# Attention stage of a two-layer streaming encoder: order of keys, values and scores, the side rows' norm, and where weight units are split

## The diff under test

Units of the output product and their places in the order of loads stay as they are. What changes:

- On VectorE the side rows' first statistics (`norm_half(1, 1, 0)`) go between the two low halves of the own rows' norm, and the rest of that norm ahead of the splits for the queries. On TensorE both halves of the side rows' turn come after the first unit of `qb 1, 0` instead of the third.
- TensorE makes `keys 0`, then the last quarter of `qb 1`, then scores 0 and 1, then values 0; and values 1 after the turn of batch 0 and of the second queries. Values 1 get a PSUM bank of their own (6), free once the logits of batch 0 have been read.
- More weight units are split before the batches (`rows1` 2+2, `out` 2, `queries` 3, 1, 2, `keys 0` 1), fewer among them.
- Low halves of three output units (`ob` 2, 3 and 4 in their order) are made by VectorE instead of GpSimd.
- The two extra raw buffers, which lie in the side rows' memory, begin with unit `("ob", 1, 2)` instead of `("ob", 0, 1)`.

```diff
     panel(("qb", 1, 0), [("qb", 1, k) for k in range(3)])
-    for name in [("values", 0), ("keys", 0), ("keys", 1)]:
+    panel(("keys", 0), [("kv", k) for k in range(4)])
+    panel(("qb", 1, 1), [("qb", 1, 3)])
+    for name in [("values", 0), ("keys", 1), ("values", 1)]:
         panel(name, [("kv", k) for k in range(4)])
-    panel(("qb", 1, 1), [("qb", 1, 3)])
-    panel(("values", 1), [("kv", k) for k in range(4)])
...
-RAW_STAGES = [(0, RAW), (UNIT_NO[WEIGHTS[N_MIXER]], RAW_EXTRA), (UNIT_NO[("ob", 0, 1)], RAW_SIDE),
+RAW_STAGES = [(0, RAW), (UNIT_NO[WEIGHTS[N_MIXER]], RAW_EXTRA), (UNIT_NO[("ob", 1, 2)], RAW_SIDE),
...
-POOL_ATTENTION = [1, 1, 0, 0, 1, 1, 1, 1, 1, 1, 1, 1]
+POOL_ATTENTION = [1, 1, 0, 0, 1, 1, 0, 0, 0, 1, 1, 1]
...
     for n in range(2):
-        points.append((("rows1", n), DONE[("out", 0, FG - 1, 1)], 1))
-    after(("out", 0, FG - 1, 1), 1)
+        points.append((("rows1", n), DONE[("out", 0, FG - 1, 1)], 2))
+    after(("out", 0, FG - 1, 1), 2)
     for n in range(3):
-        points.append((("queries", n), DONE[("qb", 0)], [1, 5, 0][n]))
-    after(("qb", 1, 0), 2)
+        points.append((("queries", n), DONE[("qb", 1, 0)], [3, 1, 2][n]))
+    after(("keys", 0), 1)
     for b in range(BATCHES):
-        points.append((("batch", b), DONE[("values", 1)], [2, 1, 2, 1][b]))
+        points.append((("batch", b), DONE[("values", 1)], [2, 0, 1, 1][b]))
...
                 split_hi(act, ("rows1", 0))
+                split_hi(act, ("rows1", 1))
                 norm_scalar(act, 1, 0, ACC[0])
...
                 split_lo(dve, ("rows1", 0))
-                norm_split_vector(dve, 1, 0, ACC[0], lambda: split_lo(dve, ("rows1", 1)))
-                split_lo(dve, ("out", 0, FG - 1, 1))
+                norm_split_half(dve, 1, 0, ACC[0], 0)
+                norm_half(dve, 1, 1, 0)
+                norm_split_half(dve, 1, 0, ACC[0], 1)
...
+        VT = [2, 6]
...
-                to = bank[2][0:n, 2 * P * t:2 * P * (t + 1)]
+                if t == 1:
+
+                    pe.wait_ge(a_lg, 1)
+                to = bank[VT[t]][0:n, 0:2 * P]
...
             product(pe, ("qb", 1, 0), XH[0][:, 0:6], XL[0][:, 0:6], P, bank[1][:, :], True, False,
-                    between={1: lambda: q_turn(0), 3: lambda: norm_tensor(pe, 1, 1, ACC[1])})
-            values_of(0)
+                    between={1: lambda: (q_turn(0), norm_tensor(pe, 1, 1, ACC[1]))})
             pe.wait_ge(n_lo[1], 4)
             keys(0)
+            product(pe, ("qb", 1, 1), XH[0][:, 6:], XL[0][:, 6:], P, bank[1][:, :], False, True)
             scores(0)
             scores(1)
+            values_of(0)
             keys(1)
-            product(pe, ("qb", 1, 1), XH[0][:, 6:], XL[0][:, 6:], P, bank[1][:, :], False, True)
-            values_of(1)
             turn(0)
             pe.wait_ge(a_kev, 2)
             q_turn(1)
+            values_of(1)
             turn(1)
...
-            norm_stats(dve, 1, 1)
-            split_lo(dve, ("queries", 0))
+            norm_half(dve, 1, 1, 1)
+            norm_total(dve, 1, 1)
             norm_rows(dve, 1, 1)
+            split_lo(dve, ("out", 0, FG - 1, 1))
+            norm_split_vector(dve, 1, 1, ACC[1])
             split_lo(dve, ("queries", 1))
             split_lo(dve, ("queries", 2))
-            norm_split_vector(dve, 1, 1, ACC[1])
             dve.wait_ge(a_sk, 1)
             dve.wait_ge(a_bfm, 2)
             logits(0)
-            split_lo(dve, ("qb", 1, 0))
             logits(1)
```

More of the change, by code:

```diff
@@ L1968, in values_of @@
                 act.wait_ge(gemm, DONE[("values", t)])
-                nc.scalar.activation(VV[t][0:n, :], bank[2][0:n, 2 * P * t:2 * P * (t + 1)], ACT.Copy).then_inc(a_vev, 1)
+                nc.scalar.activation(VV[t][0:n, :], bank[VT[t]][0:n, 0:2 * P], ACT.Copy).then_inc(a_vev, 1)
             def exps(b):
@@ L1993, in attended @@
                 nc.scalar.activation(YH[0][:, 2 * b:2 * b + 2, :], src, ACT.Copy).then_inc(a_ohi, 1)
-            split_hi(act, ("rows1", 1))
             split_hi(act, ("out", 0, FG - 1, 1))
@@ L2000, in attn_scalar @@
             split_hi(act, ("queries", 1))
-            split_hi(act, ("queries", 2))
+            norm_scalar(act, 1, 1, ACC[1])
             queries_turned(0)
@@ L2006, in attn_scalar @@
             m.then_inc(a_snk, 1)
-            norm_scalar(act, 1, 1, ACC[1])
-            values_of(0)
+            split_hi(act, ("queries", 2))
             keys(0)
-            split_hi(act, ("qb", 1, 0))
+            split_hi(act, ("keys", 0))
             exps(0)
@@ L2188, in later_gpsimd @@
             ffn_splits(0)
-            split_pool(pool, ("out", 0, FG - 1, 1))
-            split_pool(pool, ("queries", 0))
+            split_pool(pool, ("rows1", 1))
             norm_gpsimd(pool, 1, 1)
             rows_ready(pool, 1, 1)
-            split_pool(pool, ("queries", 1))
+            split_pool(pool, ("queries", 0))
             rows(2)
             rows_used(1)
-            split_pool(pool, ("queries", 2))
-            split_pool(pool, ("qb", 1, 0))
+            split_pool(pool, ("keys", 0))
             split_pool(pool, ("batch", 0))
```

## What the kernel has to compute

```python
for layer in range(DEPTH):                       # DEPTH = 2, N_A = 1
    if layer < N_A:
        mix = hgrn2_mixer(h, w_in_a[layer], ...)
    else:
        mix = swa_sink_mixer(h, w_q_b[j], k_sh, v_sh, sinks_b[j], w_out_b[j], bias_meta, bias_band, band_mask)
    h = layer_norm(ALPHA * h + mix, ln_gain[layer, 0], ln_bias[layer, 0])
    h = layer_norm(ALPHA * h + swiglu(h, w_ffn_in[layer], w_ffn_out[layer]), ln_gain[layer, 1], ln_bias[layer, 1])
    if layer == N_A - 1:
        k_flat, v_flat = jnp.split(h @ w_kv, 2, axis=-1)
# swa_sink_mixer: q = x @ w_q; logits = q k^T + bias (a band of 16 meta tokens, the previous chunk of 64 and the own one);
# softmax with a learned sink in the denominator; o = p v; return o @ w_out
```

## The kernel as it stood

| | |
|---|---|
| median of 3 timed runs | 683.18 us (681.71 to 721.86) |
| the profiled execution | 679.32 us |
| its span on the slowest core (core 3) | 677.7 us |
| the other cores' spans | 667.7 to 676.6 us |
| mean granted TensorE clock, core 3 / core 2 / the others | 0.968 / 0.969 / 0.995 to 0.998 |
| PE busy | 663.0 us (98%) |
| DVE, ACT, POOL busy | 463.3 (68%), 358.9 (53%), 121.5 (18%) |

### Its profile

One profiled execution on the slowest core, in us unless ns is written; L12 is line 12 of the kernel. 1 busy time (PEld: TensorE's weight loads), 2 busy tenths in 40 slices (PEclk: granted clock), 3 DMA queues, 4 the chain that ended last, 5 costly groups with the idle time before them and its releaser, 6 DMA issues.

```text
span 677.7 us, 10974 instructions; the slowest of 8 cores (667.7 to 677.7 us)
## 1 busy us (share of the span) xinstructions
PE 663.0 (98%) x3464; PEld 552.8 (82%) x3464; DVE 463.3 (68%) x635; ACT 358.9 (53%) x522; POOL 121.5 (18%) x91
## 2 busy tenths in 40 slices
PE   8999999999999999999999999999999999999995
PEld 6898878888988888887777988899978778888884
DVE  4643577772933658767974777777676769887785
ACT  4742475545441666646523555554345685576661
POOL 0205520000452500003404000000008540000000
PEclk9999999999999999999999999999999999888887
DMA  8972499934631512248656997787723969999960
GB/s 239 263 200 93 142 176 104 205 98 125 197 115 52 178 50 63 94 156 267 211 194 189 271 290 223 226 254 211 215 90 106 285 232 230 346 332 319 344 228 32
DMA packets 35735, 129.54 MB, mean 191 GB/s; under 512 B 4080, under 2 KB 4288, under 8 KB 35680
## 3 DMA queue, kind: packets, MB, share of 16 engines
q1 hardware_dynamic: 32256, 116.73, 55.3%
q0 software_dynamic: 3008, 11.62, 9.3%
q10 hardware_dynamic: 416, 0.50, 0.3%
HBM read 124.50 MB, written 4.33 MB: 190 GB/s over the span
## 4 chain that ended last, share of the span: by engine, by line
PE 89%; DVE 4%; DMA 3%; issue 2%; ACT 1%; POOL 0%; DVEq 0%; SPq 0%; ACTq 0%; POOLq 0%
PE bank L591 15%; PE bank L593 15%; PE bank L592 15%; PE bank L1478 9%; PE bank L1581 5%; PE bank L1582 5%; PE bank L1583 5%; PE bank L1479 4%; PE bank L728 4%; PE bank L729 2%; PE bank L671 2%; PE bank L824 2%; DMA raw<-in_weights 1%; DMA side_raw<-in_weights 1%; DVE WL L562 1%
## 5 line engine op out<-in xcount | busy, mean ns | idle before, releaser
L562 DVE TENSOR_TENSOR WL<-raw,WH 128x1024 fp32r<-128x1024 f32 x134 | 163.9, 1272 | 47.9 <-ACT WH L553 47.8
L553 ACT ACTIVATE WH<-raw 128x1024 fp32r<-128x1024 f32 x146 | 145.8, 1050 | 16.8 <-DMA raw<-in_weights 14.0
L591 PE MATMUL bank<-WH,XRH 128*128 128x512 f32 x224 | 90.0, 402 | 0.0
L592 PE MATMUL bank<-WL,XRH 128*128 128x512 f32 x224 | 88.8, 396 | 0.0
L593 PE MATMUL bank<-WH,XRL 128*128 128x512 f32 x224 | 88.7, 396 | 0.0
L1478 PE MATMUL bank<-XB,WH 128*128 128x416 f32 x288 | 87.3, 368 | 0.0
L591 PE MATMUL bank<-WH,XB 128*128 128x512 f32 (+1 forms) x200 | 83.8, 419 | 1.2 <-DVE WL L562 0.9
L593 PE MATMUL bank<-WH,XB 128*128 128x512 f32 (+1 forms) x200 | 81.8, 409 | 0.0
L592 PE MATMUL bank<-WL,XB 128*128 128x512 f32 (+1 forms) x200 | 81.7, 409 | 0.0
L562 DVE TENSOR_TENSOR XRL<-raw,XRH 128x1024 fp32r<-128x1024 f32 x28 | 39.3, 1408 | 60.8 <-ACT XRH L553 60.8
L1479 PE MATMUL bank<-XB,WL 128*128 128x208 f32 x288 | 74.3, 258 | 0.0
(11 more groups left out here) (239 smaller groups left out, 1218.2 us busy)
## 6 DMA issues: line engine op xcount, KB each, us to landing
raw<-in_weights SPq DMA_DIRECT2D x146, 512.0 KB, 6.4
raw<-in_hist SPq DMA_DIRECT2D x28, 512.0 KB, 5.5
raw_late<-in_weights SPq DMA_DIRECT2D x18, 512.0 KB, 17.8
bias_raw<-in_weights SPq DMA_DIRECT2D x12, 512.0 KB, 19.1
bias_scratch<-AO POOLq DMA_DIRECT2D x1, 3712.0 KB, 41.3
out_raw<-in_weights SPq DMA_DIRECT2D x6, 512.0 KB, 18.3
R<-in_weights SPq DMA_DIRECT2D x5, 512.0 KB, 18.9
side_raw<-in_weights SPq DMA_DIRECT2D x5, 512.0 KB, 19.1
```

The lines of the kernel that those rows point to most:

```text
L553: nc.scalar.activation(hi, raw_of(u), ACT.Copy).then_inc(hi_done, 1)
L562: nc.vector.tensor_tensor(lo, raw_of(u), hi.bitcast(F32), ALU.subtract)\
L591: nc.tensor.matmul(to, sh, wh, start=one, stop=False)
L592: nc.tensor.matmul(to, sh, wl, start=False, stop=False)
```

## Forecast, written ahead of the run

TensorE was taken to bound the attention stage and nearly the whole span. Its three waits summed to 1.8 us; with a few tenths perhaps returning, 1.6 us came off: 683.2 - 1.6 = 681.6 us, range 677.5 to 685.0 us.

## On the chip

New time over old: 1.0029, so close to no change.

The changed kernel took 683.99 us (median of 20 runs), the kernel before 682.24 us (20 runs): ratio 1.0029, 95% interval 1.0020 to 1.0038. It is slower, by 0.29% or about 2.0 us (0.0029 x 682.24), which is far inside 2%. The forecast was 1.6 us faster. All ratios compare fast executions alone; in the others the cores of a die ran at a lower clock, so a ratio can differ from that of the two medians. The profiled execution took 682.72 us.

The account below looks back on a forecast made before the run.

Parts of the forecast that it names:

- all three of TensorE's short waits in the attention stage: Slowest core: 0.8 us before first scores, 0.4 us before batch 0's turn, 0.6 us before batch 1's; together 1.8 us.
- TensorE bounds the stage, and its three waits are what there is to gain: Attention stage: TensorE bounds it, idle for others only 1.8 us, 0.3% of the time; 1.6 us taken off.
- The keys' copy is hidden: Before the first scores: the last quarter of the queries between keys and scores hides the copy; the wait was 0.8 us.
- Softmax has more matmuls beneath it: Batch 0's softmax: scores come ahead of values 0 and keys 1, giving it more matmuls beneath; no separate size given.
- The load into the side rows' memory: Before batch 0's exponentials: this 7.14 us load ends no later than before and is no longer ahead of them.
- fall into a part where it waited: Low halves moved to VectorE land where it waited; from 530 us it was busy 5.97 of 10 us.
- The first queries: put at nothing: First queries: no wait there among the forecast's three; only a few tenths as new waits from the earlier norm.
- The wait before the turn of batch 1: Before batch 1's turn: 0.6 us for a copy of batch 0's turned rows, to be covered by values 1.
- The way to a slower time that I named: Queries and keys: late side rows' norm and splits ahead of ScalarE's copies make TensorE wait 2 to 3 us; 684.5 us.
- The clock behind the stage, unaltered: Behind the attention stage: granted clock 0.83 and near it from 570 us, 1.00 before; the change alters nothing in this.

## Afterwards

### Why the prediction was wrong

The prediction was 681.6 us, 1.6 us under the kernel before, because all three of TensorE's short waits in the attention stage were to go. The kernel became slower, ratio 1.0029 (1.0020 to 1.0038), about 2.0 us. Its 683.99 us do lie in the range that I gave, 677.5 to 685.0 us; the direction and its reason were wrong. It started from 683.2 us, a median of three runs; over 20 runs the kernel before took 682.24 us.

**The main cause.** The change put more weight splits into the in-order queues of VectorE and ScalarE ahead of the steps that TensorE waits for, and on VectorE the last three of these splits lasted 2.6 to 3.1 us each on the slowest core instead of 1.2 us, as they took turns with GpSimd's subtractions. TensorE's waits in the stage rose from 1.64 to 3.58 us a core, by 1.94 us; on the two cores whose clock was alike in both profiles the waits rose by 2.1 and 1.7 us and the spans by 1.8 us each. With only the third stage of splits moved behind the keys' copy and the softmax, matmuls in the new order, the ratio was 1.0000 (0.9987 to 1.0014), where the changed kernel had 1.0037 (1.0021 to 1.0052) on another chip. With, besides, only one low half instead of two ahead of the first half of the norm of a core's own rows, it was 0.9980 (0.9967 to 0.9993), beside that 1.0037 on the same chip: 3.5 us (679.08 - 675.57) from the places of a few splits and of one half of the side rows' norm. All the rest of the change is in that kernel too, so the loss doesn't come from it.

A second cost came behind the waits on some cores. On cores 0 and 6 TensorE's clock was at its lower level for some us after a wait of 1.8 us, which is an estimated 1.4 us of work on core 0 (2 us at 0.50 and 2 us at 0.79 instead of 1.00). On another chip five of eight cores had such a stretch. How much of the 2.0 us it makes was not measured; it goes with the waits, and with the third stage of splits moved no core had such a stretch between 500 and 560 us.

Step by step:

- *TensorE bounds the stage, and its three waits are what there is to gain: right.* They were 1.8 us on the slowest core. With both of the edits just named the kernel took 1.0 us off the whole (676.61 - 675.57), less than my 1.6 us, as waits of 0.8 us a core were left.
- *"The keys' copy is hidden": wrong.* The last quarter of the queries does stand between keys and scores, 1.4 us of work. But on ScalarE the copy stands behind a high half that waited up to 3.09 us for its load. TensorE waited up to 2.0 us there, against 0.8 us before. I looked at the cover on TensorE and not at what stood ahead of the copy in ScalarE's queue. With the splits moved behind the copy the wait was gone on every core.
- *"Softmax has more matmuls beneath it": wrong.* From the end of the scores to batch 0's turn there were keys 1, the last quarter of the queries and values 1, some 7.1 us by the timeline; now there are values 0 and keys 1, some 5.8 us. That is enough if the logits start with the scores: the wait before that turn was then 0.2 us on six of eight cores. It isn't if they start 2 us later: the wait was 0.5 to 2.0 us.
- *The load into the side rows' memory, no longer ahead of batch 0's exponentials: right, but worth nothing.* It landed at 526.1 and 527.7 us on cores 0 and 3, before at 528.4 us on core 3. The exponentials now waited for VectorE's maxima of the logits instead, 3.79 us on core 0.
- *The moved low halves "fall into a part where it waited": this step failed most.* The figure that I gave for it, 5.97 of 10 us busy, is of the stretch from 530 us, mostly behind the logits; the three landed at 518 to 527 us, ahead of them. VectorE had been idle there too, 5.02 us before the logits, but I put the cost of the three at nothing and left out what GpSimd does at the time. Beside its three subtractions they took 8.90 us (2.64 + 3.13 + 3.13), against 3.7 us alone (3 x 1.22), and the last ended at 527.1 us, 1.1 us after GpSimd's last. Moved behind the softmax, where GpSimd was idle, two of them took 2.35 us.
- *The first queries: put at nothing.* Two low halves ahead of the first norm half of a core's own rows took 4.55 us beside GpSimd's, and TensorE waited 1.0 us for that half on all eight cores.
- *The wait before the turn of batch 1: right.* The 0.6 us is gone, with values 1 ahead of it.
- *The way to a slower time that I named* was the side rows' norm, late for its turn, and splits ahead of ScalarE's copies, with 684.5 us. The time is close to the 683.99 us measured, in part by luck: the norm was in time for its turn on every core, and the old waits were to be saved in it, of which the one before batch 0's turn grew. The splits ahead of ScalarE's copies were right.
- *The clock behind the stage, unaltered: right in that it isn't the cause.* On a chip where it stays at 1.00 after 570 us the changed kernel is slower by as much (1.0037). What the forecast put at nothing is the clock inside the stage, behind a wait.

The Trainium skill, in "SBUF — State Buffer", section "Who interferes with whom", states that VectorE and GpSimd share one pair of ports, that a VectorE instruction with two inputs in SBUF contends with a GpSimd instruction that reads SBUF, and that scalings and copies in a two-port mode do too: the one that comes later is blocked, not slowed a little. The traces agree: a subtraction of two SBUF tensors went from 1.22 to as much as 3.42 us and one scaling from 0.32 to 4.86 us, ending 1.1 and 0.1 us after one of GpSimd's had ended, while the logits' addition with one input in PSUM took 1.08 us in either case.

### What to carry to other kernels

An idle stretch of VectorE is worth less than its length while GpSimd works on SBUF: count what both make of two-input work in one queue. Before filling idle time with early work, follow each engine's queue to the next step that the bounding engine waits for, and see whether anything put ahead of it may itself wait for a load. And early work that frees a buffer can't be put off freely either: here two low halves 6.7 and 4.5 us later made a wait of 5.9 to 7.1 us, through the load and the next engine's queue.

### What the runs showed of the hardware that was not expected

- Subtractions on VectorE and GpSimd take turns, so that their times nearly add up. In the changed kernel, from 503.05 to 509.86 us, two of VectorE's (2.35 us alone) and two of GpSimd's (4.76 us in a kernel where VectorE made none beside them) ended within 6.81 us; one after the other is 7.11 us. Who goes next varied: at 504.19 us VectorE's second was held up until GpSimd's first had ended (506.53 us); from 514.76 us both of VectorE's took 1.22 us each, and GpSimd's, begun at 515.05 us, took 4.35 us.
- The clock falls after some waits of less than 2 us and not after others. In the changed kernel, on the chip of the first profile, TensorE's wait of 1.8 us on cores 0 and 6 was followed by the lower level, 1.2 GHz; on cores 1, 2 and 5, with 1.7 to 2.0 us, it stayed at 2.4 GHz. Stretches of core 0 (busy us of each engine, granted clock, DMA share, GB/s):

```profile
532.00:534.00 2.00, 0.45 (x2) 0.46 (x3) 1.70 (x6) 1.61 (x8) 0.00 (x0) 0.86 0.94 236
534.00:536.00 2.00, 2.00 (x12) 1.93 (x11) 1.22 (x5) 0.41 (x1) 0.00 (x0) 0.50 0.93 303
536.00:538.00 2.00, 2.00 (x16) 2.00 (x15) 0.28 (x1) 1.05 (x3) 0.00 (x0) 0.79 0.29 111
```

  Why some cores and not others stays open.
- From 570 us on the chip on which the result was measured grants 0.81 of the clock to a busy TensorE on some cores: with the kernel before on cores 2 and 3 (676.6 and 677.7 us), while the six others had 1.00 (667.7 to 672.2 us), and with the changed kernel on all eight. The two other chips grant 1.00 on every core in the profiles; the kernel before takes 675 to 677 us there instead of 682 us. At 1.00 TensorE waits 2.1 to 5.3 us a core for VectorE in that part (changed kernel); at 0.81 it did not wait there.
